# Score products of two attention units side by side, with VectorE's order changed in odd units

### What is the reference?

```python
x = x + 0.5 * swiglu(rmsnorm(x, ffn1_norm), ...)
h = rmsnorm(x, mix_norm)
q, k, v = split(h @ w_qkv + b_qkv)           # 16 query heads, 4 key heads of 64
# chunks of 64 rows; each sees its own chunk and the one before it (128 keys)
scores = einsum('bcqkgd,bcskd->bckgqs', q, band(k)) / 8
probs = softmax(concat([scores, sink]))[..., :-1]
o = einsum('bckgqs,bcskd->bcqkgd', probs, band(v))
x = x + o @ w_o + b_o
x = x + 0.5 * swiglu(rmsnorm(x, ffn2_norm), ...)
return rmsnorm(x, final_norm)
```

### What does the change do?

Units u+1 and u+2 have their scores computed one after the other inside odd unit u, after its second long product and before its products with values; unit 0 begins with the scores of 0 and 1. Odd units' scores go to banks 4 and 5, so that the ring keeps banks 6 and 7 alone from late in the projections to the end of the first half's output product. In odd units VectorE takes the maxima before the output of u-2 instead of behind it.

```diff
+def ring_bank(r):
+    if r < R_QKV + QKV_UNITS + 2:
+        return 4 + r % 4
+    return 6 + r % 2 if r < R_O + O_UNITS else 4 + (r + 2) % 4
+
+def ring_before(r):
+    before = [n for n in range(r) if ring_bank(n) == ring_bank(r)]
+    return RING + before[-1] + 1 if before else 1
+
+def score_bank(u, s):
+    return 4 * (u % 2) + s
...
-                pe.wait_ge(ring_free, r + 1)
+                pe.wait_ge(ring_free, ring_before(r))
...
             def scores(u):
...
-                if u >= 1:
-                    pe.wait_ge(exp_done, 2 * u)
+                if u >= 2:
+                    pe.wait_ge(exp_done, 2 * (u - 1))
...
+            def score_pair(u):
+                scores(u)
+                scores(u + 1)
...
             for u in range(8):
-                scores(u)
+                if u == 0:
+                    score_pair(0)
                 if u % 4 == 0:
                     qk_unit(1, tile)
                     tile += 1
...
                 qk_unit(1, tile, part=1)
                 tile += 1
+                if u % 2:
+                    score_pair(u + 1)
                 if u >= 1:
                     times_v(u - 1)

             for u in range(8, 16):
-                scores(u)
                 o_unit(0, 2 * (u - 8))
                 turn_probs(u - 1)
                 o_unit(0, 2 * (u - 8) + 1)
+                if u % 2 and u < 15:
+                    score_pair(u + 1)
                 times_v(u - 1)
...
             def maxima(u):
                 for s in range(2):
-                    if u >= 2 and s == 0:
+                    if u >= 2 and s == 0 and u % 2 == 0:
                         take_output(u - 2)
...
+                if u >= 2 and u % 2:
+                    take_output(u - 2)
```

More of the change, by code:

```diff
@@ L764, in v_unit @@
                     pe.wait_ge(proj_ready, S_QKV + 12 * half + 2)
-                pe.wait_ge(ring_free, r + 1)
+                pe.wait_ge(ring_free, ring_before(r))
                 slots = slice(QKV_SLOT[0], QKV_SLOT[1] + 1, QKV_SLOT[1] - QKV_SLOT[0])
-                three_passes(banks[4 + r % RING][:, 0:KV_DIM],
+                three_passes(banks[ring_bank(r)][:, 0:KV_DIM],
                              [((hT[:, half, 0, k, j * P:(j + 1) * P], hT[:, half, 1, k, j * P:(j + 1) * P]),
@@ L776, in qk_unit @@
                     pe.wait_ge(proj_ready, S_QKV + 12 * half + j + 1)
-                    pe.wait_ge(ring_free, r + 1)
+                    pe.wait_ge(ring_free, ring_before(r))
                 ks = range(KD) if part is None else range(4 * part, 4 * part + 4)
-                mm = three_passes(banks[4 + r % RING][:, :], columns(QKV_SLOT[j % 3], half, ks),
+                mm = three_passes(banks[ring_bank(r)][:, :], columns(QKV_SLOT[j % 3], half, ks),
                                   part != 1, part != 0)
@@ L793, in o_unit @@
                 pe.wait_ge(o_ready, 8 * half + 4 * heads + j + 1)
-                pe.wait_ge(ring_free, r + 1)
-                three_passes(banks[4 + r % RING][:, :],
+                pe.wait_ge(ring_free, ring_before(r))
+                three_passes(banks[ring_bank(r)][:, :],
                              [((hT[:, half, 0, 4 * heads + f, rows], hT[:, half, 1, 4 * heads + f, rows]),
@@ L818, in scores @@
                                 for n in range(2):
-                                    mm = pe.matmul(banks[s][:, col + 64 * n:col + 64 * n + 64], lhs,
+                                    mm = pe.matmul(banks[score_bank(u, s)][:, col + 64 * n:col + 64 * n + 64], lhs,
                                                    k_T[rows, i, 0:64], start=True, stop=True)
                             else:
-                                mm = pe.matmul(banks[s][:, col:col + P], lhs,
+                                mm = pe.matmul(banks[score_bank(u, s)][:, col:col + P], lhs,
                                                k_T[rows, i, 64 * (c - 1):64 * (c + 1)], start=True, stop=True)
@@ L1210, in exps @@
                         lo = 64 if n in first else 0
-                        act.activation(probs[:, b % 4, n, lo:], banks[s][:, n * P + lo:(n + 1) * P], ACT.Exp,
+                        act.activation(probs[:, b % 4, n, lo:], banks[score_bank(u, s)][:, n * P + lo:(n + 1) * P], ACT.Exp,
                                        bias=soft[:, NEG_MAX, b % 4, n:n + 1],
@@ L1752, in take_v @@
                 dve.wait_ge(ring_full, r + 1)
-                dve.tensor_tensor(v_at[:, 2 * (4 * half + j) + 1, :], banks[4 + r % RING][:, 0:KV_DIM],
+                dve.tensor_tensor(v_at[:, 2 * (4 * half + j) + 1, :], banks[ring_bank(r)][:, 0:KV_DIM],
                                   v_bias[:, :], ALU.add).then_inc(ring_free, 1)
@@ L1760, in take_qk @@
                 dve.wait_ge(ring_full, r + 1)
-                src = banks[4 + r % RING][:, :]
+                src = banks[ring_bank(r)][:, :]
                 if kind == "k":
@@ L1817, in maxima @@
                     dve.wait_ge(scores_done, b + 1)
-                    step(dve.tensor_reduce(soft[:, TOP, b % 4, :], banks[s][:, :].rearrange("p (j k) -> p j k", j=4),
+                    step(dve.tensor_reduce(soft[:, TOP, b % 4, :], banks[score_bank(u, s)][:, :].rearrange("p (j k) -> p j k", j=4),
                                            AX.X, ALU.max, negate=True))
@@ L1866, in add_o @@
                 cols = x_res[:, 4 * half + n % 4, dh * HALF:(dh + 1) * HALF]
-                dve.scalar_tensor_tensor(out=cols, in0=banks[4 + r % RING][:, :], scalar=1.0, in1=cols,
+                dve.scalar_tensor_tensor(out=cols, in0=banks[ring_bank(r)][:, :], scalar=1.0, in1=cols,
                                          op0=ALU.mult, op1=ALU.add).then_inc(ring_free, 1)
```

### Where does the old version spend its time?

One profiled execution on the slowest core, in us unless ns is written; L12 is line 12 of the kernel. 1 busy time (PEld: TensorE's weight loads), 2 busy tenths in 40 slices (PEclk: granted clock), 3 DMA queues, 4 the chain that ended last, 5 costly groups with the idle time before them and its releaser, 6 DMA issues.

```text
span 1594.2 us, 21762 instructions
## 1 busy us (share of the span) xinstructions
PE 1573.1 (99%) x7432; PEld 1310.2 (82%) x7432; DVE 1054.3 (66%) x1811; ACT 688.0 (43%) x1422; POOL 58.9 (4%) x52
## 2 busy tenths in 40 slices
PE   6999999999999999999999999999999999999998
PEld 5888888888888888888888888888888888888886
DVE  7965556565468755953678777766555555497666
ACT  7433333333244444633566655433333333344454
POOL 0000000000000000050222100000000000000000
PEclk9999999999999999999999999999999999999999
DMA  5343222222485333443222422332333332874343
GB/s 175 112 138 120 99 99 99 99 99 99 152 329 186 112 95 97 126 102 83 53 55 66 161 91 80 112 119 99 99 111 115 114 111 73 299 244 137 94 133 119
DMA packets 157735, 195.59 MB, mean 123 GB/s; under 512 B 43617, under 2 KB 96993, under 8 KB 157665
## 3 DMA queue, kind: packets, MB, share of 16 engines
q1 hardware_dynamic: 157520, 194.42, 37.8%
q10 hardware_dynamic: 144, 0.26, 0.0%
HBM read 145.89 MB, written 48.76 MB: 122 GB/s over the span
## 4 chain that ended last, share of the span: by engine, by line
PE 95%; DVE 2%; DMA 1%; ACT 1%; issue 1%; SPq 0%; DVEq 0%; ACTq 0%
PE bank L601 92%; PE bank L822 1%; PE bank L836 1%; DMA stage_u<-in_ffn_w_up 1%; PE bank L631 1%; PE bank L750 0%; DVE hn L1390 0%; DVE raw L1506 0%; DMA a_raw<-hidden_forms 0%; ACT forms L939 0%; DVE slot L1454 0%; DVE forms L1427 0%; ACT x_res L945 0%; ACT slot L966 0%; DVE w L1362 0%
## 5 line engine op out<-in xcount | busy, mean ns | idle before, releaser
L601 PE MATMUL bank<-forms,slot 128*128 128x512 f32 x3744 | 852.1, 389 | 0.7 <-DVE forms L1427 0.3
L601 PEld LDWEIGHTS bank<-forms,slot 128*128 128x128 f32 x3744 | 701.8, 188 | 147.4 <-issue 1.4
L601 PE MATMUL bank<-b_ring,a_ring 128*128 128x512 f32 x1848 | 420.6, 389 | 0.1
L601 PEld LDWEIGHTS bank<-b_ring,a_ring 128*128 128x128 f32 x1848 | 346.5, 188 | 72.3 <-DVE b_ring L1558 0.5
L1002 ACT ACTIVATE buf<-bank 128x512 f32<-128x512 f32 x120 | 71.5, 598 | 333.9 <-PE bank L601 332.7
L1523 DVE TENSOR_TENSOR buf<-buf,bank 128x512 f32<-128x512 f32 x120 | 82.1, 686 | 181.9 <-PE bank L601 94.3
L1020 ACT ACTIVATE a_ring<-a_raw 128x512 fp32r<-128x512 f32 x154 | 97.0, 630 | 211.0 <-DMA a_raw<-hidden_forms 211.0
L1555 DVE TENSOR_TENSOR a_ring<-a_raw,a_ring 128x512 fp32r<-128x512 f32 x154 | 106.2, 689 | 108.8 <-ACT a_ring L1020 108.7
L601 PE MATMUL bank<-w,hT 128*128 128x512 f32 (+1 forms) x576 | 116.9, 358 | 0.6 <-DVE w L1362 0.6
L601 PE MATMUL bank<-hT,w 128*128 128x512 f32 x480 | 114.3, 394 | 0.0
L601 PEld LDWEIGHTS bank<-w,hT 128*128 128x128 f32 x576 | 93.6, 189 | 15.8 <-DVE w L1362 0.8
(11 more groups left out here) (126 smaller groups left out, 1177.8 us busy)
## 6 DMA issues: line engine op xcount, KB each, us to landing
a_raw<-hidden_forms SPq DMA_DIRECT2D x154, 256.0 KB, 2.7
hidden_forms<-buf SPq DMA_DIRECT2D x148, 256.0 KB, 2.1
stage_g<-in_ffn_w_gate SPq DMA_DIRECT2D x22, 1024.0 KB, 5.5
stage_u<-in_ffn_w_up SPq DMA_DIRECT2D x22, 1024.0 KB, 7.9
down_w<-in_ffn_w_down SPq DMA_DIRECT2D x16, 1024.0 KB, 9.0
x_res<-in_x SPq DMA_DIRECT2D x16, 512.0 KB, 8.2
stage_qkv<-in_attn_w_qkv SPq DMA_DIRECT2D x32, 256.0 KB, 3.7
stage_o<-in_attn_w_o SPq DMA_DIRECT2D x64, 128.0 KB, 2.9
```

Source lines behind the costliest of these rows:

```text
L601: mm = pe.matmul(psum, lhs, rhs, start=(first and n == 0 and v == 0), stop=(last and n == len(parts) - 1 and v == 2), skip_group_check=True)
```

### How long did it take before?

| what | value |
|---|---|
| median of 3 runs | 1596.43 us (1596.07 to 1596.8) |
| span of the profiled execution | 1594.2 us |
| busy: TensorE, VectorE, ScalarE | 1573.1, 1054.3, 688.0 us |
| TensorE in the chain that ended last | 95% |
| TensorE busy from 743.5 to 783.5 us | 40.00 us |
| TensorE busy from 783.5 to 827 us | 43.50 us |
| TensorE busy from 827 to 910 us | 82.41 us |
| granted clock in these three stretches | 1.00 |
| waits of TensorE from 742 to 915 us | one, 0.6 us, for VectorE's split of w (L1362), at 827 us |

### What was predicted before the run?

TensorE, busy almost throughout, was taken to bound the attention stage. Terms of -2.1, +3.0 and +1.8 us summed to +2.7 us: about 1599.1 us, 1598.8 with allowance for overlap, range 1594.5 to 1602.0 us.

### Faster or slower?

Run time stayed within half a per cent, up by 0.37%.

The changed kernel took 1602.27 us (1602.07 to 1602.7, 5 runs) against 1596.55 us for the kernel before: ratio 1.0037, 95% interval 1.0026 to 1.0048. It is 5.7 us slower. The granted clock was 0.999 in every run of the changed kernel. The kernel before has L601, L822 and L836 for them.)

What follows compares the result with a forecast made beforehand.

Steps and rivals of the forecast that it cites:

- the two waits: Attention stage: TensorE waits about 0.5 us in each of six even units and about 0.3 us, six times, in odd units.
- what comes back: Attention stage: 1.5 us from eight of sixteen score blocks, plus TensorE's 0.6 us output-weights wait at unit 8; sum -2.1 us.
- The even unit's wait: Products with values, reached at about 6.5 us instead of 7.6, wait about 0.5 us for probabilities' low parts; +3.0 us.
- The odd unit's wait: Transposes wait about 0.3 us for take_output, now behind 2.0 us of maxima; six times, +1.8 us.
- the score blocks alone: Attention stage: 16 score products take about 0.2 us over their own pace; eight of sixteen blocks lose this, 1.5 us.
- The rival of no wait, 1594.3 us: Attention stage: VectorE and ScalarE run ahead in odd units, even units' chain moves forward, no wait appears; no separate chance given.
- The ring of two banks: Ring's banks, halved to two: said to be evicted in time; no cost was counted.

### Why was the prediction wrong?

**The main cause of the measured 5.7 us: TensorE waits twice in most pairs of units, because the place of the score pair takes away the work that hid VectorE's chain.** Away from the ends of the stage two units took 18.20 us before and 19.43 us after. With the pair moved behind the products with values and nothing else altered they took 17.80 us, and the kernel 1592.90 us. With the pair left in front and VectorE's old order put back they took 18.68 us, and the kernel 1599.36 us. So the pairing gives 0.40 us per pair of units, the wait of the even unit costs 0.88 us, and the wait of the odd unit 0.75 us more. VectorE's chain itself hardly moves: in an even unit it reaches the low parts of the probabilities 6.15 us after the unit's start with the pair in front, 6.20 us with the pair at the unit's head. TensorE would come to them after 6.36 us in the one, and comes after 8.46 us in the other.

**The direction and the two waits were right.** The prediction said that an even unit, without scores at its head, reaches its products with values before VectorE has split the probabilities, and that an odd unit reaches its transposes before the output is taken, which now stands behind the maxima. Six waits of each kind are listed after the change, and none of them before.

**The step that failed is the size of these two waits.** The prediction's sum of +2.7 us (1599.1 us, with an allowance for overlap 1598.8, range to 1602.0 us) came out at +5.7 us. It had +3.0 us for the even units, +1.8 us for the odd ones and -2.1 us for what comes back; the traces show about 5.3, 3.8 and -3.2 us:

- The even unit's wait was put at 0.5 us. TensorE began the products with values 3.45 us after the second long product in place of 2.82 us, 0.63 us late, and then took 1.68 us over them in place of 1.43 us, since the second half of the probabilities was late as well: 0.88 us, six times. The prediction's own figures (low parts from 6.1 us on, 0.63 us for the first, TensorE there at 6.5) leave 0.23 us of waiting for the first half and 0.86 us until both are there. The start of the low parts was forecast well (measured 6.15 us). What failed was the other side: TensorE arrives after 6.36 us (2.75, 0.79 for the transposes, 2.82), not 6.5, and it starts 0.16 us after the first low part ends, a hop that the sum left out.
- The odd unit's wait was put at 0.3 us. The transposes began 3.48 us after the unit's start in place of 2.75 us: 0.73 us. VectorE began the maxima 0.67 us after the unit's start, not 0.4, from the end of the output's low part to the first transpose another 0.15 us went by, and TensorE would have arrived after 2.75 us, not 2.9. In units 3 and 7 the wait was shorter: the transposes came 3.34 us after the start, against 2.88 us with VectorE's old order.
- What comes back was put at 2.1 us. The kernel with the pair behind shows 3.2 us, with only 0.2 us of waiting listed in the stage. Two units gain 0.40 us, where 0.2 us had been counted for the score blocks alone. These take 1.99 us together in place of 1.10 and 1.09: 0.20 us. The other half is next to them: a long product behind the products with values reaches the transposes in 2.75 us, behind scores in 2.86 us, and products with values take 1.43 us before a long product, 1.52 us before scores.

The Trainium skill says that a change of the tiling mode drains TensorE (TensorEngine Tiling (Array Packing), Key Properties); scores use 64 rows and the rest 128. The trace agrees that changes of mode cost time, 0.40 us for two changes saved; that it is a drain no run here shows by itself.

By start times the sum closes. The stage takes 161.68 us with the pair in front and 152.48 us with it behind, 9.2 us apart. Six even waits of about 0.88 us, four odd ones of 0.73 and two of 0.46 make 9.1 us. The two waits of weight loads for the split weights, which no sum had, add 0.2 us each, and the kernel with the pair behind has one wait of its own, 0.4 us from start to start. The list of waits adds up to 5.7 us only, and that it equals the slowdown is chance. It counts idle time from the modelled end of the last matmul (0.57 us where the start was 0.73 us late), and it has none of the late second half. The Trainium skill says that the profiler works out a matmul's end instead of observing it (Perfetto Trace Analysis, Tensor Engine Instruction (MATMUL, LD_WEIGHTS)); these rows agree with that.

**The rival of no wait, 1594.3 us, did not come, but its premise holds for another place of the pair.** With the pair at the head of the even unit, VectorE does run ahead in odd units, and the waits vanish but for 0.2 us.

**The ring of two banks** was said to be harmless. Halved alone it left the time at 1596.14 us against 1596.09 us: shown.

**VectorE's old order put back** returned 2.9 us, less than 0.75 us for each of six odd units. The start times show where the rest went: 0.96 us is gained by the start of unit 9, since the two odd waits up to there, of units 3 and 7, were the shorter ones, then 0.75 us per pair, 3.20 us in all at the start of unit 15. There 0.31 us is lost again, because that unit has no score pair ahead of its products with values and waits for the low parts instead.

**What stays open:** with the pair at the head of the even unit only the new order of VectorE was run, so whether the maxima must come first there is not shown.

### What carries over to other kernels?

Independent work on the bounding engine is also cover for the chains on the other engines: before moving a block, find which of its neighbours lived on the time that it took, unit by unit, and move it to the place where it covers the tightest one. Here the same pair of blocks costs 5.7 us on one side of a 1.4 us product and gives back 3.2 us on the other. Size a new wait from start to start, with the hop between engines (0.15 and 0.16 us in the two kinds of wait here, from the end of VectorE's instruction to the start of the matmul) and the half that comes second, and not from the idle time that the list of waits shows.

### What was not expected of the hardware?

The idle time listed for TensorE is smaller than what it loses: 0.57 us listed for a start that was 0.73 us late, 0.44 us for a loss of 0.88 us, and 0.2 us lost where only the weight load is listed as waiting. Long products also run nearer to their own pace behind the products with values (2.75 us to the transposes) than behind scores of 64 rows (2.86 us).
